# A 256-point Fourier transform along time, split by the parity of the frequency

## Chip, cores and metric

The kernel runs on one core of a Trainium2 chip. The metric is the device time of one execution in microseconds (us); the figure for a kernel is the median of its runs.

## What is computed

The reference is two hybrid transformer blocks over 256 tokens and 2048 channels, everything in float32. The first block projects its input to queries, keys, values, a gate `z`, 1024 Fourier channels `f`, and two wide gates. The queries, keys and values go through a short convolution and a gated delta rule; `f` goes through a two-dimensional Fourier transform, over time and over 128 channels in each of 8 groups; both results are projected up, gated, summed and projected again, and an MLP follows. The second block has a spatial gating, a state space and a cross-attention branch. The change touches only the Fourier branch:

```python
def fourier_branch(f, w_lin):
    b, t, _ = f.shape
    fg = f.astype(jnp.float32).reshape(b, t, N_FOURIER_GROUPS, FOURIER_GROUP_DIM)
    fr = jnp.real(jnp.fft.fft2(fg, axes=(1, 3), norm="ortho"))
    return fr.reshape(b, t, FOURIER_WIDTH).astype(f.dtype) @ w_lin
```

## The kernel before, in words

**Weights as a stream.** All projections are one stream of weight units. A unit is 1 MB: 512 rows by 512 columns of a weight matrix. SyncE loads a unit into one of four `raw` buffers, ScalarE rounds it to a high part `w_hi` (line 805), VectorE subtracts to get the low part `w_lo` (line 1247), and TensorE multiplies it with the activations in 24 matmuls of 512 columns (lines 2052 to 2054: high times high, low times high, high times low). A chunk is 512 output columns, 4 units long in this part. When it is complete, ScalarE empties its two PSUM banks (line 892).

**What sets the order.** The table that `schedule()` builds puts every other step at a place of the stream: each unit has a place behind its first half and one behind its second half, and every engine runs through the same table. Nothing is reordered at run time; an engine that has to wait holds up what stands behind it. TensorE issues its small steps between the halves of units.

**The Fourier branch.** The first 8 units (numbers 0 to 7, two chunks) make `f`: ScalarE empties them to `f_rows`, 2 tiles of 128 time steps by 1024 channels, the first chunk behind unit 4, the second behind unit 7. Step `fourier(g)`, g from 0 to 8, stands behind unit 8 + g. On TensorE it has two parts:

- the time stage of group g (line 2163): for each of the two time tiles a matmul with the group's 128 channels as stationary operand and 512 columns of the constant `dft` (256 cosines and 256 sines) as moving operand, summed in one bank. ScalarE copies the bank to `fp` (line 940).
- the channel stage of group g - 1 (lines 2157 and 2158): the 128-point cosine matrix times the 256 cosine columns of `fp`, plus the negative sine matrix times its 256 sine columns. ScalarE and VectorE split the result into `b_hi` and `b_lo` (lines 936 and 1457), the operand of the projection `w_fourier` much later.

These matmuls take float32 operands, while those of the stream take rounded ones.

**Around it.** Between units 8 and 16 stand also the steps `scalars` (decay rates), `decays` (line 2143), and the convolution of the first half of the queries: `conv_in` behind unit 12 (transposes on line 2176, then VectorE), `conv_silu` behind unit 14 (ScalarE, lines 958 and 964), `conv_norm` behind unit 15 (TensorE, line 2184, reading `squares`). GpSimd has nothing before unit 16 but two small memsets of `padT` (lines 1123 and 1124), which line 949 on ScalarE needs behind unit 12.

Of the kernel before, what the change touches and what calls it, by code (L numbers as in the profile page):

```python
# [18 lines left out]
ALU = mybir.AluOpType  # L19
ACT = mybir.ActivationFunctionType  # L20
AX = mybir.AxisListType

P = 128
T = 256
NT = T // P
D = 2048
KD = D // P
W = 1024
KW = W // P
HD = 128  # L30
NW = 512
# [5 lines left out]
EARLY = 2  # L37
EPS = 1e-6
NPIECE = 8
LEVELS = (1, 2, 4, 8, 16, 32)  # L40
MAGIC = 12582912.0
TWO_PI = (6.28125, 0.0019340515136718750, 1.2556659146e-06)
# [38 lines left out]
INDEX = {(c[0], c[1]): i for i, c in enumerate(CHUNKS)}  # L81
FIRST = list(np.cumsum([0] + [c[2] for c in CHUNKS]))
FIRST = [int(f) for f in FIRST]
# [5 lines left out]
def emptied(i, by):  # L89

    return EMPTIED[2 * i + (by == "dve")]
# [29 lines left out]
def mask_constants():  # L121

    r, c = np.meshgrid(np.arange(P), np.arange(P), indexing="ij")
    same = r // 64 == c // 64
    out = {"ident": r == c, "ones": r >= 0, "LE": same & (r <= c), "GE": same & (r >= c),
           "GT": same & (r > c), "LT": same & (r < c), "causal": r <= c,
           "chunk": np.concatenate([r // 64 == 0, r // 64 == 1], 1)}
    half = slice(0, 64)
    packed = lambda m: np.concatenate([m[half, half], m[half, half]], 0)
    lower = [(r // (2 * s) == c // (2 * s)) & (r // s % 2 == 1) & (c // s % 2 == 0) for s in LEVELS]  # L130
    out["upto"] = np.concatenate([packed(r <= c), packed(r >= c), packed(r <= c)], 1)
    out["unit"] = packed(r == c)
    out["level"] = np.concatenate([packed(x) for m in lower for x in (m.T, m)] +
                                  [packed(lower[0]), packed(lower[0].T)], 1)
    out = {k: v.astype(np.float32) for k, v in out.items()}
    t = np.arange(T)
    a = 2 * np.pi * np.outer(t, t) / T
    cs = np.concatenate([np.cos(a), np.sin(a)], 1) / np.sqrt(T)
    d = np.arange(P)
    b = 2 * np.pi * np.outer(d, d) / P  # L140
    dft = np.concatenate([cs.reshape(NT, P, 2 * T)[0], cs.reshape(NT, P, 2 * T)[1],
                          np.cos(b) / np.sqrt(P), -np.sin(b) / np.sqrt(P)], 1)
    return out, dft.astype(np.float32)


# [16 lines left out]
def schedule():  # L162
# [5 lines left out]
    put = lambda slot, *step: put_at(2 * slot + 1, *step)  # L168
    f = end("w_f", 1)
# [2 lines left out]
    put(f + 4, "decays")  # L172
    for g in range(9):
        put(f + g, "fourier", g)
    for half in (0, 1):
        for x, name in enumerate(("w_q", "w_k")):
            at = 2 * end(name, half) + 1
            put_at(at, "conv_in", half, x, 0)
            put_at(at + 2, "conv_in", half, x, 1)
            put_at(at + 4, "conv_silu", half, x)  # L180
            put_at(at + 6, "conv_norm", half, x)
            if x:
                put_at(at + 8, "conv_root", half)
        at = end("w_v", half)
        steps = delta_steps(half)
        places = 2 * ((end("w_q", 1) - 4 if half == 0 else end("w_gate_a", 3) - 1) - at) - 1
        for i, step in enumerate(steps):
            put_at(2 * at + 1 + i * places // len(steps), *step)
# [4 lines left out]
    at = 2 * end("w_gate_a", 3) - 1  # L193
# [15 lines left out]
    f = end("w_dn_up", 3)  # L209
# [9 lines left out]
    a = end(f"w_mlp_down{NPIECE - 1}", 3)  # L219
# [4 lines left out]
    p = NPIECE - 1  # L224
# [8 lines left out]
    a = end("w2_bx", 1) + 1  # L233
# [14 lines left out]
    a = max(a + 12, end("w2_xg", 1) + 1)  # L248
# [10 lines left out]
    for k in range(12):  # L259
        j, n = (0, 2, 1)[(k - 2) // 4], (k - 2) % 4  # L260
# [54 lines left out]
def build(nc, t_in, out, old, new):  # L315

    with ExitStack() as ctx:
# [43 lines left out]
        def region(name, kb, shape, dt=F32):  # L361
            assert dr + kb * KB + int(np.prod(shape[1:])) * 4 <= 52984 * 4, name
            return at(name, dr + kb * KB, shape, dt)
# [11 lines left out]
        f_rows = region("f_rows", 48, [P, NT, W])  # L375
# [1 line left out]
        stage = region("stage", 56, [P, 4, NW])  # L377
        gate_in = region("gate_in", 56, [P, 2, NT, NW])
        work_b = at("work_b", bb + 16 * KB, [P, 8, NW])
        dft = region("dft", 40, [P, 1280])  # L380
        fp = region("fp", 36, [P, 2, NW])
        padT = at("padT", bb + 16 * KB, [P, 4, 260])
        convT = at("convT", bb + 16 * KB + 4160, [P, 4, T])
# [411 lines left out]
        def _(act):  # L795
# [137 lines left out]
            def fourier(g):  # L933
                if g >= 1:
                    act.wait_ge(pe_done, me.at(f"fourier{g}.out"))
                    act.activation(b_hi[0][:, g - 1, :], bank_of("f_out", g)[:, 0:T], ACT.Copy)\
                        .then_inc(act_done, me.done(f"fourier{g}.hi"))
                if g < 8:
                    act.wait_ge(pe_done, me.at(f"fourier{g}.time"))
                    act.activation(fp[:, g % 2, :], bank_of("f_time", g), ACT.Copy)\  # L940
                        .then_inc(act_done, me.done(f"fourier{g}.P"))

            def conv_in(half, x, part):
# [169 lines left out]
        def _(pool):  # L1113
            me = Side("pool", pool, done, old, new)

            def pads(half):
# [6 lines left out]
                pool.memset(padT[:, :, 0:2], 0.0).then_inc(pool_done, me.done())  # L1123
                pool.memset(padT[:, :, 258:260], 0.0).then_inc(pool_done, me.done("pad0" if half == 0 else "pad1"))

            def key_rows(half):
                pool.wait_ge(pe_done, me.at("fourier8.out"))
                pool.wait_ge(act_done, me.at("fourier7.P"))
                pool.memset(o_rows[:, :, 4 * half:4 * half + 4, :], 0.0).then_inc(pool_done, me.done(f"o_zero{half}"))
# [88 lines left out]
            def ssm_small(part):  # L1218
                if part != 2:
# [7 lines left out]
                pool.memset(c_out[:, :, :, :], 0.0).then_inc(pool_done, me.done("c_out.zero"))  # L1227

            steps = {"conv_in": lambda half, x, part: pads(half) if (x, part) == (0, 0) else None,
                     "key_rows": key_rows, "gram": gram, "decay": decay, "turn": turn, "solve_x": solve_x,  # L1230
                     "scan_new": scan_new, "ssm": ssm, "sg_norm": sg_norm, "ssm_small": ssm_small}
            for n in range(UNITS):
                if not LOOP0 <= n < LOOP0 + LOOP_UNITS:
# [750 lines left out]
        def _(pe):  # L1984
# [4 lines left out]
            def take_bank(tag, j, reader):  # L1989

                turn_of_banks[0] += 1
                return this_bank((turn_of_banks[0] - 1) % 4, tag, j, reader)
# [155 lines left out]

            def fourier(g):
                if g == 0:  # L2150
                    pe.wait_ge(act_emptied, emptied(INDEX[("w_f", 1)], "act"))
                    pe.wait_ge(loaded["dft"], 16)
                if g >= 1:
                    pe.wait_ge(act_done, me.at(f"fourier{g - 1}.P"))
                    b = take_bank("f_out", g, f"fourier{g}.lo")
                    x = fp[:, (g - 1) % 2, :]
                    pe.matmul(b[:, 0:T], dft[:, 1024:1152], x[:, 0:T], start=True, stop=False)
                    pe.matmul(b[:, 0:T], dft[:, 1152:1280], x[:, T:2 * T], start=False, stop=True)\
                        .then_inc(pe_done, me.done(f"fourier{g}.out"))
                if g < 8:  # L2160
                    b = take_bank("f_time", g, f"fourier{g}.P")
                    for t in range(NT):
                        ins = pe.matmul(b, f_rows[:, t, g * P:(g + 1) * P], dft[:, t * NW:(t + 1) * NW],  # L2163
                                        start=t == 0, stop=t == 1)
                    ins.then_inc(pe_done, me.done(f"fourier{g}.time"))

            def conv_in(half, x, part):
# [357 lines left out]
```

## Time and profile before

| | us |
|---|---|
| median of 3 runs | 2503.02 |
| lowest, highest | 2501.32, 2507.14 |
| profiled execution | 2503.86 |
| its span, first to last instruction | 2501.9 |
| TensorE busy with matmuls in it | 2447.2 (98%) |
| VectorE, ScalarE, GpSimd busy | 1529.7, 1032.3, 267.5 |

A float32 matmul appears in the profile as two rows, one for each of two passes, each with a weight load of its own (PEld): the 16 matmuls of line 2163 are 32 rows. The recorded lengths of successive passes overlap (four of 592 ns on line 2163 take 1.88 us together); what a pass takes out of the engine's time is read from the chain of waits, where the pieces follow each other without overlap.

### The profile page before, as it was taken

The page shows a single profiled execution, that of the slowest core. Times are in us where ns is not written, and L with a number is a line of the kernel's source. Part 1 is how long each engine was busy: PE and PEld are TensorE (multiplying, and loading weights), DVE is VectorE, ACT ScalarE, POOL GpSimd, SP SyncE. Part 2 cuts the span into 40 slices and gives each one's busy share as a digit, 9 for nine tenths or more (in the row PEclk, how much of TensorE's full clock was granted, in tenths as well). Part 3 has the DMA queues.
Part 4 walks back from the last instruction along what each step waited for, and adds up shares of the span by engine and source line. Part 5 has one row for each costly group of instructions (what it writes and reads, how often), then busy time and mean ns, then how long its engine had stood idle before and what let it go on. Part 6 is the DMA issues. An engine that isn't in the chain of part 4 may idle for free.

```text
span 2501.9 us, 31868 instructions
## 1 busy us (share of the span) xinstructions
PE 2447.2 (98%) x13450; PEld 1998.2 (80%) x13450; DVE 1529.7 (61%) x1525; ACT 1032.3 (41%) x859; POOL 267.5 (11%) x222
## 2 busy tenths in 40 slices
PE   7999999999999999999999999999999999999898
PEld 6788888877788888887888888877777777888776
DVE  6365456556667455455445566789999964445564
ACT  4454345323334434433444434343344444543242
POOL 0002200210000000000000000055555200000000
PEclk9999999999999999999999999999999999999999
DMA  6343444346654555455555556665555566565453
GB/s 245 128 149 122 138 175 169 120 135 235 251 197 167 185 188 192 178 196 184 190 185 192 191 201 201 224 229 193 200 191 189 194 260 218 186 233 221 194 224 137
DMA packets 83661, 475.72 MB, mean 190 GB/s; under 512 B 8640, under 2 KB 8768, under 8 KB 31808
## 3 DMA queue, kind: packets, MB, share of 16 engines
q1 hardware_dynamic: 83520, 473.64, 53.1%
q8 instruction: 112, 1.84, 0.3%
q14 instruction: 29, 0.24, 0.0%
HBM read 450.54 MB, written 23.07 MB: 189 GB/s over the span
## 4 chain that ended last, share of the span: by engine, by line
PE 89%; DMA 5%; DVE 3%; ACT 2%; issue 1%; SPq 0%; DVEq 0%; ACTq 0%
PE acc L2052 27%; PE acc L2054 26%; PE acc L2053 26%; DMA raw<-in_w 4%; PE banks L2210 3%; PE banks L2063 1%; PE banks L2266 1%; ACT w_hi L805 1%; DMA spilled<-stage 1%; DVE w_lo L1247 1%; PE banks L2333 1%; PE banks L2346 1%; PE banks L2163 1%; DVE y_rows L1429 0%; DVE gate_in L1417 0%
## 5 line engine op out<-in xcount | busy, mean ns | idle before, releaser
L1247 DVE TENSOR_TENSOR w_lo<-raw,w_hi 128x2048 fp32r<-128x2048 f32 x394 | 907.1, 2305 | 633.4 <-ACT w_hi L805 632.1
L805 ACT ACTIVATE w_hi<-raw 128x2048 fp32r<-128x2048 f32 x394 | 751.9, 1914 | 660.5 <-DMA raw<-in_w 658.5
L2052 PE MATMUL acc<-w_hi,a_hi 128*128 128x512 f32 x2112 | 844.8, 400 | 27.7 <-DVE w_lo L1247 15.7
L2054 PE MATMUL acc<-w_hi,a_lo 128*128 128x512 f32 x2112 | 825.3, 391 | 0.0
L2053 PE MATMUL acc<-w_lo,a_hi 128*128 128x512 f32 x2112 | 825.1, 391 | 0.0
L2052 PEld LDWEIGHTS acc<-w_hi,a_hi 128*128 128x128 f32 x2112 | 397.7, 188 | 133.4 <-issue 28.9
L2054 PEld LDWEIGHTS acc<-w_hi,a_lo 128*128 128x128 f32 x2112 | 397.4, 188 | 85.5
L2053 PEld LDWEIGHTS acc<-w_lo,a_hi 128*128 128x128 f32 x2112 | 398.1, 189 | 79.7 <-issue 1.4
L2052 PE MATMUL acc<-w_hi,b_hi 128*128 128x512 f32 x928 | 364.6, 393 | 0.0
L2054 PE MATMUL acc<-w_hi,b_lo 128*128 128x512 f32 x928 | 361.8, 390 | 0.0
L2053 PE MATMUL acc<-w_lo,b_hi 128*128 128x512 f32 x928 | 361.4, 389 | 0.0
L2054 PEld LDWEIGHTS acc<-w_hi,b_lo 128*128 128x128 f32 x928 | 174.3, 188 | 36.7
L2053 PEld LDWEIGHTS acc<-w_lo,b_hi 128*128 128x128 f32 x928 | 174.6, 188 | 35.5
L2052 PEld LDWEIGHTS acc<-w_hi,b_hi 128*128 128x128 f32 x928 | 174.6, 188 | 35.1
L1227 POOL MEMSET c_out<- 128x2048 f32 x1 | 1.8, 1812 | 1042.7 <-DMA spilled<-stage_b 1042.7
L892 ACT ACTIVATE stage<-acc,stats 128x512 f32<-128x512 f32 x72 | 45.6, 686 | 126.9 <-PE acc L2054 122.2
L1403 DVE TENSOR_TENSOR x_rows<-x_rows,acc 128x512 f32<-128x512 f32 x72 | 46.2, 682 | 38.5 <-PE acc L2054 38.5
L1197 POOL TENSOR_TENSOR rot<-pow_a,pow_b 128x256 f32<-128x256 f32 x32 | 47.6, 1487 | 177.7 <-DVE s_out L1838 132.3
L1824 DVE TENSOR_TENSOR_SCAN prod<-rad,prod 128x256 f32<-128x256 f32 x64 | 55.7, 928 | 0.6
L833 ACT ACTIVATE a_hi<-ts 128x512 fp32r<-128x512 f32 x28 | 17.7, 631 | 88.5 <-DVE ts L1274 88.5
L2052 PE MATMUL acc<-w_hi,m_hi 128*128 128x512 f32 x128 | 50.6, 395 | 0.0
L2053 PE MATMUL acc<-w_lo,m_hi 128*128 128x512 f32 x128 | 50.5, 395 | 0.0
(349 smaller groups left out, 1673.9 us busy)
## 6 DMA issues: line engine op xcount, KB each, us to landing
raw<-in_w SPq DMA_DIRECT2D x396, 1024.0 KB, 4.8
spilled<-stage SPq DMA_DIRECT2D x72, 256.0 KB, 5.8
gate_in<-spilled SPq DMA_DIRECT2D x20, 512.0 KB, 4.0
x_rows<-in_x SPq DMA_DIRECT2D x4, 512.0 KB, 9.9
x_rows<-in_x SPq DMA_DIRECT2D x1, 2048.0 KB, 10.4
mem_rows<-in_mem SPq DMA_DIRECT2D x2, 1024.0 KB, 5.5
spilled<-stage_b SPq DMA_DIRECT2D x8, 256.0 KB, 5.9
out<-y_rows SPq DMA_DIRECT2D x4, 512.0 KB, 2.7
```

The costliest lines, as they stand in the source:

```text
L805: act.activation(w_hi[:, n % HIGH, :], raw[:, n % RAW, :], ACT.Copy)\
L892: act.activation(dst, src, func, scale=rms(norm, t)).then_inc(act_emptied, 1)
L1197: pool.tensor_tensor(c_[:, g], pa[0][:, g], pb[0][:, g], ALU.mult).then_inc(pool_done, me.done())
L1247: dve.tensor_tensor(w_lo[:, n % RAW, :], raw[:, n % RAW, :], w_hi[:, n % HIGH, :].bitcast(F32), ALU.subtract).then_inc(lo_split, 1)
L1403: ins = dve.tensor_tensor(x_rows[:, t, cs], x_rows[:, t, cs], src, ALU.add)
L1824: dve.tensor_tensor_scan(pr[z + 1][:, g], r_, pr[z][:, g], 0.0, ALU.mult, ALU.add)\
L2052: pe.matmul(o, hi[:, tk], wh, start=first, stop=False)
L2053: pe.matmul(o, hi[:, tk], wl, start=False, stop=False)
L2054: ins = pe.matmul(o, lo[:, tk], wh, start=False, stop=last)
L2063: ins = pe.transpose(b[:, q * P:(q + 1) * P], src(q), ident)
L2163: ins = pe.matmul(b, f_rows[:, t, g * P:(g + 1) * P], dft[:, t * NW:(t + 1) * NW], start=t == 0, stop=t == 1)
L2210: ins = pe.matmul(b[rs, cs], lhs[rs, cs], rhs(k, rs), start=True, stop=True)
```

## The change

The time stage uses that a transform of 256 points at even frequencies is one of 128 points of the sum of the two halves of time, and at odd frequencies one of 128 points of their difference; and since the input is real, that 65 of the frequencies of each parity are enough, the others being mirror images. GpSimd makes sum and difference in a new step `fold`, one for each chunk of `f`, into a new buffer `folded`. TensorE then does one matmul of 130 columns (65 cosines, 65 sines) for each parity. ScalarE's copy to `fp` is 260 columns wide and interleaves the parities, so that `fp` holds frequencies 0 to 129 in order, cosines first. The channel stage makes frequencies 0 to 128 with two matmuls of 129 columns, and 129 to 255 with two of 127 columns that read columns 127 to 1 of `fp` backwards, the sine part with the opposite sign. `dft` shrinks from 1280 to 644 columns.

```diff
--- before.py
+++ after.py
@@ -37,6 +37,7 @@
 EARLY = 2
 EPS = 1e-6
 NPIECE = 8
+HF = 65
 LEVELS = (1, 2, 4, 8, 16, 32)
 MAGIC = 12582912.0
 TWO_PI = (6.28125, 0.0019340515136718750, 1.2556659146e-06)
@@ -133,13 +134,14 @@
     out["level"] = np.concatenate([packed(x) for m in lower for x in (m.T, m)] +
                                   [packed(lower[0]), packed(lower[0].T)], 1)
     out = {k: v.astype(np.float32) for k, v in out.items()}
-    t = np.arange(T)
-    a = 2 * np.pi * np.outer(t, t) / T
-    cs = np.concatenate([np.cos(a), np.sin(a)], 1) / np.sqrt(T)
+    half = np.arange(T // 2)
+    time = []
+    for parity in range(2):
+        a = 2 * np.pi * np.outer(half, 2 * np.arange(HF) + parity) / T
+        time += [np.cos(a) / np.sqrt(T), np.sin(a) / np.sqrt(T)]
     d = np.arange(P)
     b = 2 * np.pi * np.outer(d, d) / P
-    dft = np.concatenate([cs.reshape(NT, P, 2 * T)[0], cs.reshape(NT, P, 2 * T)[1],
-                          np.cos(b) / np.sqrt(P), -np.sin(b) / np.sqrt(P)], 1)
+    dft = np.concatenate(time + [np.cos(b) / np.sqrt(P), -np.sin(b) / np.sqrt(P), np.sin(b) / np.sqrt(P)], 1)
     return out, dft.astype(np.float32)
 
 
@@ -172,6 +174,8 @@
     put(f + 4, "decays")
     for g in range(9):
         put(f + g, "fourier", g)
+    put(FIRST[1], "fold", 0)
+    put(f - 1, "fold", 1)
     for half in (0, 1):
         for x, name in enumerate(("w_q", "w_k")):
             at = 2 * end(name, half) + 1
@@ -377,7 +381,8 @@
         stage = region("stage", 56, [P, 4, NW])
         gate_in = region("gate_in", 56, [P, 2, NT, NW])
         work_b = at("work_b", bb + 16 * KB, [P, 8, NW])
-        dft = region("dft", 40, [P, 1280])
+        dft = region("dft", 40, [P, 4 * HF + 3 * P])
+        folded = region("folded", 8, [P, 2, W])
         fp = region("fp", 36, [P, 2, NW])
         padT = at("padT", bb + 16 * KB, [P, 4, 260])
         convT = at("convT", bb + 16 * KB + 4160, [P, 4, T])
@@ -937,7 +942,9 @@
                         .then_inc(act_done, me.done(f"fourier{g}.hi"))
                 if g < 8:
                     act.wait_ge(pe_done, me.at(f"fourier{g}.time"))
-                    act.activation(fp[:, g % 2, :], bank_of("f_time", g), ACT.Copy)\
+                    by = lambda order: "p (r z m) -> p r z m" if order else "p (z m r) -> p r z m"
+                    act.activation(fp[:, g % 2, 0:4 * HF].rearrange(by(0), r=2, z=2),
+                                   bank_of("f_time", g)[:, 0:4 * HF].rearrange(by(1), r=2, z=2), ACT.Copy)\
                         .then_inc(act_done, me.done(f"fourier{g}.P"))
 
             def conv_in(half, x, part):
@@ -1122,6 +1129,13 @@
                     pool.wait_ge(act_done, me.at("scan0.3.vnew"))
                 pool.memset(padT[:, :, 0:2], 0.0).then_inc(pool_done, me.done())
                 pool.memset(padT[:, :, 258:260], 0.0).then_inc(pool_done, me.done("pad0" if half == 0 else "pad1"))
+
+            def fold(n):
+                cs = slice(n * NW, (n + 1) * NW)
+                pool.wait_ge(act_emptied, emptied(INDEX[("w_f", n)], "act"))
+                for r, op in enumerate((ALU.add, ALU.subtract)):
+                    pool.tensor_tensor(folded[:, r, cs], f_rows[:, 0, cs], f_rows[:, 1, cs], op)\
+                        .then_inc(pool_done, me.done(f"fold{n}"))
 
             def key_rows(half):
                 pool.wait_ge(pe_done, me.at("fourier8.out"))
@@ -1227,7 +1241,7 @@
                 pool.memset(c_out[:, :, :, :], 0.0).then_inc(pool_done, me.done("c_out.zero"))
 
             steps = {"conv_in": lambda half, x, part: pads(half) if (x, part) == (0, 0) else None,
-                     "key_rows": key_rows, "gram": gram, "decay": decay, "turn": turn, "solve_x": solve_x,
+                     "key_rows": key_rows, "gram": gram, "decay": decay, "turn": turn, "solve_x": solve_x, "fold": fold,
                      "scan_new": scan_new, "ssm": ssm, "sg_norm": sg_norm, "ssm_small": ssm_small}
             for n in range(UNITS):
                 if not LOOP0 <= n < LOOP0 + LOOP_UNITS:
@@ -2148,20 +2162,24 @@
 
             def fourier(g):
                 if g == 0:
-                    pe.wait_ge(act_emptied, emptied(INDEX[("w_f", 1)], "act"))
                     pe.wait_ge(loaded["dft"], 16)
                 if g >= 1:
                     pe.wait_ge(act_done, me.at(f"fourier{g - 1}.P"))
                     b = take_bank("f_out", g, f"fourier{g}.lo")
                     x = fp[:, (g - 1) % 2, :]
-                    pe.matmul(b[:, 0:T], dft[:, 1024:1152], x[:, 0:T], start=True, stop=False)
-                    pe.matmul(b[:, 0:T], dft[:, 1152:1280], x[:, T:2 * T], start=False, stop=True)\
+                    at = 4 * HF
+                    cos, neg, sin = (dft[:, at + P * i:at + P * (i + 1)] for i in range(3))
+                    pe.matmul(b[:, 0:129], cos, x[:, 0:129], start=True, stop=False)
+                    pe.matmul(b[:, 0:129], neg, x[:, 130:259], start=False, stop=True)
+                    pe.matmul(b[:, 129:256], cos, x[:, 127:0:-1], start=True, stop=False)
+                    pe.matmul(b[:, 129:256], sin, x[:, 257:130:-1], start=False, stop=True)\
                         .then_inc(pe_done, me.done(f"fourier{g}.out"))
                 if g < 8:
+                    pe.wait_ge(pool_done, me.at(f"fold{g // 4}"))
                     b = take_bank("f_time", g, f"fourier{g}.P")
-                    for t in range(NT):
-                        ins = pe.matmul(b, f_rows[:, t, g * P:(g + 1) * P], dft[:, t * NW:(t + 1) * NW],
-                                        start=t == 0, stop=t == 1)
+                    for r in range(2):
+                        c = slice(2 * HF * r, 2 * HF * (r + 1))
+                        ins = pe.matmul(b[:, c], folded[:, r, g * P:(g + 1) * P], dft[:, c], start=True, stop=True)
                     ins.then_inc(pe_done, me.done(f"fourier{g}.time"))
 
             def conv_in(half, x, part):
```

On TensorE, behind unit 9, where `fourier(1)` stands, the rows were (`banks` is the PSUM bank that is written; of its sources, `fp` and `f_rows` are the data and `dft` the constants):

```order
305 L2157 MATMUL banks<-fp,dft 128x256 [waits dve_done,act_done]
306 L2158 MATMUL banks<-fp,dft 128x256
307 L2163 MATMUL banks<-dft,f_rows 128x512 [waits act_done]
308 L2163 MATMUL banks<-dft,f_rows 128x512
309 L2052 MATMUL acc<-w_hi,a_hi 128x512 [waits lo_split]
```

and are now:

```order
305 L2172 MATMUL banks<-fp,dft 128x129 [waits dve_done,act_done]
306 L2173 MATMUL banks<-fp,dft 128x129
307 L2174 MATMUL banks<-fp,dft 128x127
308 L2175 MATMUL banks<-fp,dft 128x127
309 L2182 MATMUL banks<-dft,folded 128x130 [waits act_done,pool_done]
310 L2182 MATMUL banks<-dft,folded 128x130
311 L2066 MATMUL acc<-w_hi,a_hi 128x512 [waits lo_split]
```

Four matmuls became six, and the first of the time stage waits for GpSimd as well.

GpSimd's own order began, before (the row ISA is GpSimd's set-up ahead of its first arithmetic instruction):

```order
6 L1123 MEMSET padT 128x4x2 [waits act_done]
7 L1124 MEMSET padT 128x4x2
8 L1129 MEMSET o_rows 128x2x512 [waits act_done,pe_done]
9 L1140 ISA
10 L1140 TENSOR_TENSOR work_b<-small,sc 128x256 [waits pe_done,dve_done]
```

and begins now:

```order
6 L1137 ISA
7 L1137 TENSOR_TENSOR folded<-f_rows 128x512 [waits act_emptied]
8 L1137 TENSOR_TENSOR folded<-f_rows 128x512
9 L1137 TENSOR_TENSOR folded<-f_rows 128x512 [waits act_emptied]
10 L1137 TENSOR_TENSOR folded<-f_rows 128x512
11 L1130 MEMSET padT 128x4x2 [waits act_done]
12 L1131 MEMSET padT 128x4x2
```

The memsets of `padT` stand behind the two folds, and so behind the emptying of the second chunk of `f`.

## Rows read from the trace of the kernel before

**Rows 1.** The page: busy time of the engines, and shares of the chain by engine.

```profile
PE 2447.2 (98%) x13450; PEld 1998.2 (80%) x13450; DVE 1529.7 (61%) x1525; ACT 1032.3 (41%) x859; POOL 267.5 (11%) x222
...
PE 89%; DMA 5%; DVE 3%; ACT 2%; issue 1%; SPq 0%; DVEq 0%; ACTq 0%
```

**Rows 2.** Busy time by stage: stretch, its length, PE, PEld, DVE, ACT, POOL, clock, DMA.

```profile
76.00:147.00 71.00, 71.00 (x312) 54.15 (x311) 31.98 (x44) 35.26 (x44) 0.21 (x1) 1.00 0.34 120
760.00:1560.00 800.00, 795.13 (x3588) 657.94 (x3587) 430.48 (x331) 338.14 (x262) 0.00 (x0) 1.00 0.54 190
```

**Rows 3.** Chain of waits, 99.9 to 115 us: start, length, what (passes).

```profile
100.19 0.43 PE banks L2157 x2
100.62 0.43 PE banks L2158 x2
101.05 1.72 PE banks L2163 x4
102.77 0.23 PE acc L2052
...
108.25 0.79 PE banks L2143 x8
...
111.80 1.72 PE banks L2163 x4
113.51 0.87 PE banks L2176 x8
```

**Rows 4.** TensorE's groups by line and shape, 70 to 150 us: count, busy, mean ns.

```profile
L2163 PE MATMUL banks<-dft,f_rows 128*128 128x512 f32 x32 | 15.0, 592 | 0.0
```

**Rows 5.** Timeline of ScalarE and VectorE, 51 to 61 us, and TensorE's one wait there.

```profile
51.80 1.24 ACT L892 ACTIVATE f_rows<-acc,stats 128x512 f32<-128x512 f32 x2
51.93 2.29 DVE L1247 TENSOR_TENSOR w_lo<-raw,w_hi 128x2048 fp32r<-128x2048 f32 x1 [1.95 <-ACT w_hi L805]
...
54.28 0.50 PE L2052 MATMUL acc<-w_hi,a_hi 128*128 128x512 f32 x1 [0.66 <-DVE w_lo L1247]
54.88 4.49 DVE L1247 TENSOR_TENSOR w_lo<-raw,w_hi 128x2048 fp32r<-128x2048 f32 x2 [0.65 <-ACT w_hi L805]
```

**Rows 6.** A GpSimd addition of 512 columns: count, length min/median/max in ns.

```profile
L1207 POOL TENSOR_TENSOR rot<-rot,ptmp x16: 1298/1589/3267, 1647.2 to 1966.8; 128x512 f32<-128x512 f32 x16
```

**Rows 7.** Timeline of VectorE and GpSimd, 1679.9 to 1684.6 us.

```profile
1679.96 2.28 DVE L1247 TENSOR_TENSOR w_lo<-raw,w_hi 128x2048 fp32r<-128x2048 f32 x1
1680.11 3.27 POOL L1207 TENSOR_TENSOR rot<-rot,ptmp 128x512 f32<-128x512 f32 x1
...
1682.16 1.77 DVE L1817 TENSOR_TENSOR prod<-prod 128x512 f32<-128x512 f32 x1
1683.86 0.68 DVE L1818 TENSOR_TENSOR prod<-prod 128x512 f32<-128x512 f32 x1
```

**Rows 8.** Timeline: second chunk of `f`, first time stage, and what follows fourier(6).

```profile
65.49 1.27 ACT L892 ACTIVATE f_rows<-acc,stats 128x512 f32<-128x512 f32 x2 [5.01 <-PE acc L2054]
...
76.21 1.88 PE L2163 MATMUL banks<-dft,f_rows 128*128 128x512 f32 x4
...
114.05 1.08 ACT L949 ACTIVATE padT<-banks 128x512 f32<-128x512 f32 x2
...
133.56 1.06 ACT L964 ACTIVATE squares<-qT 128x1024 f32<-128x1024 f32 x1
...
138.43 1.84 PE L2184 MATMUL banks<-small,squares 128*128 128x1 f32 x16
```

**Rows 9.** Weight loads of line 2163 (ns); DMA issues: count, size, us to landing.

```profile
L2163 PEld LDWEIGHTS banks<-dft,f_rows x32: 188/190/192, 76.0 to 137.6; 128*128 128x128 f32 x32
...
raw<-in_w SPq DMA_DIRECT2D x396, 1024.0 KB, 4.8
...
dft<-in_dft SPq DMA_DIRECT2D x1, 640.0 KB, 16.5
```

**Rows 10.** ScalarE's copy of the time stage: count, length min/median/max in ns.

```profile
L940 ACT ACTIVATE fp<-banks x8: 597/599/604, 78.1 to 138.6; 128x512 f32<-128x512 f32 x8
```

## The prediction, made before the changed kernel ran

> **What bounds the kernel now.** I read the busy times first: TensorE has matmuls for 2447.2 us, 98% of the span, and 89% of the chain that ended last runs through it [rows 1]. That is an average, so the table by stage comes next, for the stretch of the Fourier steps, 76 to 147 us. There TensorE is busy for 71.00 of 71.00 us, VectorE for 32, ScalarE for 35, GpSimd for 0.21, and the DMA engines for 0.34 of their time [rows 2]. The granted clock reads 1.00 there, so TensorE is at the upper of its two levels, 2.4 GHz. What is taken from TensorE's queue in this stretch comes off the end, unless a supplier is late instead. Third, the chain of waits gives what each Fourier step takes out of TensorE's time [rows 3]; the groups by line give how many there are [rows 4].
>
> **The time stage, the part that gains.** One group is now two float32 matmuls of 512 columns, four passes, 1.72 us in the chain [rows 3], or 0.43 us a pass; 32 passes in all [rows 4]. After the change a group is two matmuls of 130 columns, each again two passes with its own weight load. The nearest row is the transposes of line 2176: eight float32 passes of 128 columns, every one with its own weight load, 0.87 us, 0.109 us a pass [rows 3]. By columns a pass of 512 would shrink to 0.43 x 130 / 512 = 0.109 us as well, and 0.109 x 130 / 128 is 0.110. So a group costs 4 x 0.110 = 0.44 us, 1.28 us less than before, and eight groups save 10.2 us. The bounds: as little as column count allows (0.109, which is the same), and as much as the recorded length of a weight load, 0.188 us [rows 9], a pass; that end is a rival below. I take 0.110, since the transposes are the same kind of pass at almost the same width.
>
> **The channel stage, nearly even.** Two matmuls of 256 columns, four passes, take 0.43 + 0.43 = 0.86 us [rows 3]. Four matmuls of 129, 129, 127 and 127 columns are eight passes over the same 512 columns: 8 x 0.109 = 0.87 us. Cost 0.01 a group, 0.1 us over eight. Half of these columns are read backwards. No row shows TensorE reading with any step but forward. From below the price is nothing; from above I take the slowest plain reading of four-byte elements in the rows, GpSimd's 1.30 us for 512 elements [rows 6], 2.5 ns each: a reversed pass of 127 columns would take 0.32 instead of 0.108 us, 0.21 more, and for 32 such passes (two matmuls, two passes, eight groups) 6.8 us. I take nothing, since TensorE's own passes are the nearest row and the column order is all that differs; the upper end is a rival.
>
> **The folds.** Four GpSimd instructions of 128x512 at about 1.30 us [rows 6], 5.2 us, all beside other work. The first pair may start when the first chunk of `f` is emptied, 51.80 + 1.24 = 53.0 us [rows 5]; even after 3 us of waiting it is done by 59, and its reader, the first time stage, comes at 76.2 [rows 8]. The second pair may start at 65.49 + 1.27 = 66.8 [rows 8], and group 4 comes at 111.8 [rows 3]. Price on the path: nothing, with 17 and about 40 us to spare. Behind the second pair GpSimd has the memsets of `padT`, which move from 50 to about 70 us; ScalarE needs them at 114 [rows 8]. If the folds' cover were gone, the price would be their length, 2.6 us a pair.
>
> **The rest.** The copy to `fp` took 0.60 us for 512 columns [rows 10] and reads 260 now, written with a step of two. Its reader comes a unit later, 24 matmuls of 0.23 us [rows 3] or 5.5 us; even at twice its length it is no price. The constants shrink from 640 [rows 9] to 644 x 4 x 128 bytes, 322 KB. They are first read at 76 us, so the gain lies between nothing and 318 KB's part of the 4.8 us in which a weight unit of 1024 KB lands [rows 9], 1.5 us, if a weight load stood in line behind them. I take nothing, since line 805 and not a load is what the start waits for [rows 5].
>
> **What is late next.** A unit with its Fourier step takes 5.5 + 2.6 = 8.1 us and will take 6.8. The stream's demand rises from 120 to 120 x 8.1 / 6.8 = 143 GB/s; the long loop runs on 190 GB/s with TensorE busy for 795 of 800 us [rows 2]. So weights arrive in time. The closest supplier is ScalarE's `squares`, done at 134.6 and read at 138.4 [rows 8], 3.8 us to spare. Both hang on fourier(6), and between them lies one more step, fourier(7), that gets 1.3 us shorter: 2.5 us remain.
>
> **Sum.** 8 x 1.28 - 0.1 = 10.1 us. The profiled execution took 2503.86, which gives 2493.7; it lies 0.84 us above the median of 2503.02, which gives 2492.9. I say 2493.
>
> **Rivals.**
>
> *Weight loads set the pace.* With passes a quarter as long, a load can no longer hide behind the pass before it. If each pass took the 0.188 us of a recorded load [rows 9], a group would be 12 x 0.188 = 2.26 us against 2.58 before, 0.32 saved, 2.6 in all: 2500.4, no change that can be told. Against it: the transposes run at 0.109 a pass, and line 2143, whose passes have 8 columns, at 0.79 / 8 = 0.099 [rows 3], so the part of a load that can't be hidden is below 0.1 us. The Trainium skill, TensorE: Matmul & The Clock Gate, section Back-to-back issue gap, says that in a stream of loads and matmuls the spacing is set by both, and that a 128-column matmul there took 81 ns where the columns alone make 56. By that rule, in its proportion 81/56, the twelve short passes of a group would each take about 0.158 us and the group 1.89, an estimate by that page that would put the kernel at some 2497.5. The rows of this trace say otherwise. Chance 0.05.
>
> *Backwards is slow.* With the upper bound above, 6.8 us are given back: 2499.8, no change. This goes on to the other side: the saving is used up at 10.1 / 32 = 0.32 us more for each reversed pass, four times its 0.108, and at 0.47 more the kernel is slower by over 0.2%. At six times (0.65 us, 0.54 more) it gives back 17.3 us: 2510. For it speaks only that no row shows such a read; against it, that the stream's matmuls take 512 columns in 0.23 us and a float32 pass takes 128 in 0.109 [rows 3], so that these passes ask for their operand at half the speed at which the engine is seen to be fed. Chance 0.09: 0.03 for a mild form that leaves over 5 us of gain, 0.04 for about even, 0.02 for slower.
>
> *The folds hold up VectorE.* VectorE and GpSimd shut each other out in places: a GpSimd addition that began 0.15 us into a weight split took 3.27 instead of 1.30 us, and VectorE's next instruction 1.77 instead of 0.68 [rows 7]. At 54.28 TensorE waits for just such a split [rows 5]. It begins at 51.93, 1.1 us ahead of the earliest fold, so it should run undisturbed; the two splits behind it begin at 54.88 and the first is needed some 5.5 us after 54.28, at 59.8. Even with both instructions of the pair ahead of it (54.2 + 2.6 + 2.3 = 59.1) it is in time. If the fold comes first after all, TensorE waits up to 2.6 us more: 2495.5. The Trainium skill, SBUF — State Buffer, section Who interferes with whom, states this as an exclusive lock between a VectorE instruction with two SBUF inputs and a GpSimd instruction that reads SBUF, in whose favour the issue order decides; the trace agrees with its 3.27 and 1.77 us. Chance 0.05.
>
> *Gained and lost again.* Something later waits on a thing that does not come earlier; I found none, since loads, stores and the other engines follow TensorE's progress. At worst all is lost: 2503. Chance 0.02.
>
> **How the numbers follow.** 0.79 stays for the forecast. A measurement of this kernel can tell 0.2%, 5 us, from no change. Faster by more: forecast 0.79, folds 0.05, mild backwards 0.03, and 0.01 of the weight loads' part, 0.88. No change: 0.04 + 0.04 + 0.02 = 0.10. Slower: 0.02. The range: at the low end 2493 less 1.5 us for the constants and less 1.7, by which the lowest run lies under the median, 2490; at the high end the folds' 2495.5 and a few us of the runs' own scatter (the highest lies 4 above the median), 2498. What lies above, some 0.1, is left out.
>
> **What would show it.** Right: in the chain, the time stage as 4 pieces in 0.44 us and the channel stage as 8 in 0.87; the first time stage at the same time as before, within 1 us; line 2184, before at 138.4, near 128.2; from there on the same gaps as before. Wrong: backwards matmuls whose spacing exceeds that of the forward ones; idle time of TensorE ahead of a time stage, released by GpSimd; a longer wait at 54 us; line 2184 waiting for `squares`; or a stage behind 147 us that is longer by what the Fourier steps saved.

## The result: 17 us less, 7 more than forecast

In the first series of runs the changed kernel took 2487.35 us (median of 4 runs, 2486.48 to 2488.96) beside 2505.05 us for the kernel before (4 runs): ratio 0.9931, 95% interval 0.9918 to 0.9943. A second series gave 2487.11 (6 runs) against 2504.07 (11 runs): 0.9929, 0.9916 to 0.9942. So the change is worth about 17 us. The direction was forecast, the size was not: 2493.0 with a range of 2490 to 2498.

The page of the changed kernel, profiled at 2487.28 us, in the lines that answer to [rows 1] and its line of the queue that fetches instructions:

```profile
PE 2436.7 (98%) x13482; PEld 1998.1 (80%) x13482; DVE 1534.7 (62%) x1525; ACT 1031.0 (41%) x859; POOL 273.6 (11%) x226
...
q8 instruction: 94, 1.54, 0.2%
...
PE 86%; DMA 5%; DVE 4%; ACT 2%; issue 2%; SPq 0%; DVEq 0%; ACTq 0%
```

The same line of the kernel before, on its page (packets, MB, share):

```profile
q8 instruction: 112, 1.84, 0.3%
```

TensorE's busy time fell by 10.5 us. That this is near the forecast sum of 10.1 is chance: the stretches below put 8.3 of it into the Fourier steps. This profile's span is 16.5 us shorter, so the other 6.0 are idle time that went. And 18 packets of instructions fewer were fetched, though the program became longer: that is in no term of the sum.

**The stage itself.** The chain of waits of the changed kernel for one group (start, length, what):

```profile
96.29 0.22 PE banks L2172 x2
96.51 0.22 PE banks L2173 x2
96.73 0.22 PE banks L2174 x2
96.96 0.22 PE banks L2175 x2
97.18 0.45 PE banks L2182 x4
```

The time stage is four pieces in 0.45 us (forecast 0.44), the channel stage eight in 0.89 (forecast 0.87), against 1.72 and 0.86 in [rows 3]. Lines 2174 and 2175 read backwards and cost what lines 2172 and 2173 cost. The instructions of a forward line, of a backward line and of the time stage (length min/median/max in ns):

```profile
L2173 PE MATMUL banks<-fp,dft x16: 272/274/275, 82.7 to 137.6; 128*128 128x129 f32 x16
...
L2174 PE MATMUL banks<-fp,dft x16: 273/274/275, 82.9 to 137.8; 128*128 128x127 f32 x16
...
L2182 PE MATMUL banks<-dft,folded x32: 272/276/426, 76.1 to 129.9; 128*128 128x130 f32 x32
```

The folds ran where they were expected, in GpSimd's timeline, and TensorE's wait at 54 us was 0.68 us against 0.66 in [rows 5]:

```profile
52.98 5.56 POOL L1137 TENSOR_TENSOR folded<-f_rows 128x512 f32<-128x512 f32 x2 [52.53 <-ACT f_rows L897]
66.69 2.53 POOL L1137 TENSOR_TENSOR folded<-f_rows 128x512 f32<-128x512 f32 x2 [8.16 <-ACT f_rows L897]
```

The first pair took 5.56 us, over twice the 2.6 of the forecast. Its second fold took 3.35 us, and the two weight splits beside it 2.65 and 3.38 instead of 2.29. So VectorE and GpSimd did hold each other up, as the rival of the folds said; TensorE did not wait for it, busy for all 75.83 us from that wait to the end of the Fourier steps.

**Where the 17 us went.** I cut three profiles of the kernel before and two of the changed one at instructions that both have: the first stream matmul behind the wait at 54 us, the first matmul that reads `squares`, and one group of the transposes of `hidden` in the first round of the long loop and the same group behind its last round. From TensorE's timeline, the changed kernel first:

```profile
54.13 0.50 PE L2066 MATMUL acc<-w_hi,a_hi 128*128 128x512 f32 x1 [0.68 <-DVE w_lo L1261]
...
129.97 1.17 PE L2202 MATMUL banks<-small,squares 128*128 128x1 f32 x10
...
859.59 1.03 PE L2077 MATMUL banks<-small,hidden 128*128 128x128 f32 x8
...
1392.63 1.03 PE L2077 MATMUL banks<-small,hidden 128*128 128x128 f32 x8
```

The kernel before, whose first two cuts are in [rows 5, 8]:

```profile
869.69 1.03 PE L2063 MATMUL banks<-small,hidden 128*128 128x128 f32 x8
...
1406.84 1.03 PE L2063 MATMUL banks<-small,hidden 128*128 128x128 f32 x8
```

| stretch, us | before, three profiles | changed, two profiles | mean difference |
|---|---|---|---|
| start to 54 | 54.28, 54.97, 55.24 | 54.13, 54.53 | -0.5 |
| to `squares` (Fourier steps) | 84.15, 84.19, 84.19 | 75.84, 75.85 | -8.3 |
| to the loop's first round | 731.26, 730.95, 730.83 | 729.62, 728.53 | -1.9 |
| to behind the loop | 537.15, 537.22, 538.75 | 533.04, 533.04 | -4.7 |
| to the end | 1095.06, 1092.77, 1094.39 | 1092.77, 1093.95 | -0.7 |

The differences add up to 16.1 us, while the medians differ by 17.0 and 17.7: these five profiles leave about 1 us out. Three things want a cause: the Fourier stretch gives 8.3 where the passes give 10.1; the loop, which the change does not touch, gives over 4; and the stretch ahead of it some 2.

**The loop.** It runs three times over 32 units. Transposes of `hidden`, half a round apart, in the kernel before:

```profile
958.53 1.03 PE L2063 MATMUL banks<-small,hidden 128*128 128x128 f32 x8
...
1049.37 1.03 PE L2063 MATMUL banks<-small,hidden 128*128 128x128 f32 x8
...
1138.21 1.03 PE L2063 MATMUL banks<-small,hidden 128*128 128x128 f32 x8
```

From 958.53 to 1049.37 are 90.84 us, with a return to the loop's head between; from there to 1138.21 are 88.84, without one. The 2 us stand in the timeline at the return:

```profile
999.38 0.49 PE L2052 MATMUL acc<-w_hi,a_hi 128*128 128x512 f32 x1 [1.70 <-DVE x_rows L1403]
```

TensorE's waits over the whole loop (total, times, longest), first in the kernel before, 810 to 1400 us, then in the changed kernel, 800 to 1390 us, which lacks this one altogether:

```profile
PE acc L2052 <- DVE x_rows L1403: 3.5, 2, 1.8
...
PE banks L2077 <- ACT hidden L897: 1.4, 1, 1.4
```

The page names VectorE's `x_rows` because that ended last, at 999.08. The other suspect is the fetch of instructions: in the second round, 998 to 1177 us, the kernel before fetched

```profile
q8 instruction: 9, 0.15, 0.3%
```

and the changed kernel seven in its first round and none in the second and third. Counted from one return to the next, the kernel before fetched nine in each of its two further rounds: the 18 that its page has more. The trace also times the jump back itself, on TensorE's sequencer (PEldq; length min/median/max in ns; two jumps are taken, the third ends the loop), in the kernel before and in the changed one:

```profile
L578 PEldq COMPARE_BRANCH  x3: 79/5465/5572, 993.6 to 1353.0; - x3
...
L583 PEldq COMPARE_BRANCH  x3: 76/213/240, 983.5 to 1338.8; - x3
```

A jump that is taken lasts 5.5 us before and 0.2 after the change. The sequencer runs ahead of the matmuls (the first jump begins at 993.56 us, the last matmul of its round at 997.29), and so 1.7 and 1.8 us of the two show as idle time of TensorE. Within each long jump one packet of instructions lands, 1.4 us before the jump ends; within the short ones none does.

**Theory:** TensorE's instructions for one round are just small enough to stay where they are held, or just not, by where the first of them lies; the change put some 70 instructions ahead of the loop and moved it to a good place. **Rival:** the loads meet the loop in another phase, since the stage ahead ends 8 us earlier.

**The Fourier stretch.** In the changed kernel's chain the group behind `decays` reads

```profile
106.69 0.79 PE banks L2182 x4
107.49 1.71 PE banks L2194 x8
```

0.79 instead of 0.45 and 1.71 instead of 0.87: the granted clock read 0.50 from 107 to 110 us, the lower of the two levels, with TensorE busy throughout. **Theory:** the 24 passes of `decays`, 8 and 16 columns wide, followed by twelve more short passes and eight transposes, bring it about. (The transposes come too late for that: the clock fell at 106.7 us, within the time stage, and they begin at 107.5.) **Rival:** it came by chance.

### The profile page after: what moved, and what is told of

Read it like the earlier page. It is cut to its first block, busy times and chain, and to the rows that moved or that the text cites. A ratio compares the mean times of both kernels' runs of the same rounds, so it can differ in the third digit from the quotient of the medians.

```text
span 2485.4 us, 31943 instructions
## 1 busy us (share of the span) xinstructions
PE 2436.7 (98%) x13482; PEld 1998.1 (80%) x13482; DVE 1534.7 (62%) x1525; ACT 1031.0 (41%) x859; POOL 273.6 (11%) x226
## 4 chain that ended last, share of the span: by engine, by line
PE 86%; DMA 5%; DVE 4%; ACT 2%; issue 2%; SPq 0%; DVEq 0%; ACTq 0%
PE acc L2066 26%; PE acc L2067 25%; PE acc L2068 25%; DMA raw<-in_w 4%; PE banks L2228 3%; ACT w_hi L810 2%; PE banks L2077 1%; PE banks L2284 1%; DVE w_lo L1261 1%; PE banks L2351 1%; PE banks L2364 1%; DMA spilled<-stage 0%; DVE stats L1311 0%; DVE ts L1288 0%; DVE y_rows L1443 0%
## 5 line engine op out<-in xcount | busy, mean ns | idle before, releaser
L838 ACT ACTIVATE a_hi<-ts 128x512 fp32r<-128x512 f32 x28 | 17.7, 631 | 89.5 <-DVE ts L1288 89.5
```

## Experiments

**1. The kernel before, its loop shifted to the changed kernel's place.** No matmul is added or taken away; TensorE only gets waits that are met at once (nine ahead of a matmul become about four instructions). A place in what follows is the number of instructions of TensorE's queue ahead of the loop, modulo 256; the compiled program gives 138 before, 209 after the change, and 213 here. The 256 fit the trace: the changed kernel's queue has some 24,180 instructions, each counted once, to 94 packets, an estimate of 257 to a packet.

```diff
+                    for extra in range(9):
+                        if n >= EARLY and len(padding) < 162:
+                            padding.append(n)
+                            pe.wait_ge(lo_split, n + 1 - EARLY)
                     pe.matmul(o, hi[:, tk], wh, start=first, stop=False)
```

> The kernel before, with 75 more instructions on TensorE's queue ahead of the long loop (waits for a count that is long reached, in units 2 to 4 of the stream), so that the loop's instructions begin within 4 places of where they begin after the change, modulo 256. No matmul is added or taken away. Theory (the stalls at the loop's two repeats are instruction fetches and hang on where the loop's code begins): the stalls of 1.86 and 1.97 us are gone, the instruction queue moves about 94 packets instead of 112, and the time is 3.8 us below before's, about 2501 where before stands at 2505. Rival (the stalls went because the Fourier stage ended 8 us earlier and the loads met the loop in another phase): stalls and 112 packets as before, no change of time. On the gains at 577 to 660 (1.6 us) and at about 2040 (1.5 us) the theory says nothing; if they too show here, they come from the code's position, and the time falls by up to 3 us more.

Measured: 2497.09 us (6 runs) against 2502.66 (17 runs), ratio 0.9972, interval 0.9960 to 0.9984. The instruction queue and the waits of 810 to 1400 us:

```profile
q8 instruction: 94, 1.54, 0.2%
...
PE banks L2069 <- ACT hidden L892: 1.4, 1, 1.4
```

Both stalls are gone, and the stretch of the loop takes 533.04 us, that of the changed kernel to the last digit. The median fell by 5.6 us, 4.1 of them what the loop gives; the interval allows 4 to 10. Nothing in the Fourier stage was changed, so the rival by phase falls.

**2. The changed kernel, its loop shifted back** (the same waits, 190 instructions, place 143).

> The changed kernel, with 190 more such waits on TensorE's queue in units 2 to 7 of the stream, so that the loop's instructions begin within 5 places of where they begin in the kernel before, modulo 256. Theory (code position): stalls of about 1.9 us return at both repeats of the loop, the instruction queue moves about 112 packets, and the time is 3.8 us above the changed kernel's, about 2491. Rival (phase): no stalls, about 94 packets, 2487.3. By both, the Fourier stage keeps its gain, and the clock still falls near 107 us.

Measured: 2495.69 us (6 runs), ratio to before 0.9966, 0.9952 to 0.9980. The same two views:

```profile
q8 instruction: 113, 1.85, 0.3%
...
PE acc L2072 <- DVE x_rows L1417: 3.7, 2, 2.0
PE banks L2083 <- ACT hidden L897: 1.4, 1, 1.4
```

The stalls are back. The price was larger than expected, 8 us above the changed kernel in the first series: in this profile the loop took 538.95 us, 5.9 more, since behind the first stall the clock also fell (0.57 from 992 to 996 us), and TensorE's wait near 55 us is 1.19 instead of 0.68 us long, 0.5 more (1.17 and 1.19 in the two padded kernels of experiment 4). The rest of the 8 has no cause that is shown.

**3. Only the shorter time stage.** ScalarE writes out the mirrored half, so that the channel stage has its two forward matmuls again and TensorE no more matmuls than before (place 145).

```diff
+                    act.activation(x[:, 130:T], x[:, 126:0:-1], ACT.Copy).then_inc(act_done, me.done())
+                    act.activation(x[:, T + 130:2 * T], x[:, T + 126:T:-1], ACT.Copy, scale=-1.0)\
...
+                    pe.matmul(b[:, 0:T], cos, x[:, 0:T], start=True, stop=False)
+                    pe.matmul(b[:, 0:T], neg, x[:, T:2 * T], start=False, stop=True)\
```

> The changed kernel's folds and short time stage, but the mirrored half of the transform is written out by ScalarE (two more copies a group, one of them with its sign turned), so that the channel stage is two forward matmuls of 256 columns again, as before. TensorE then has no more matmuls than the kernel before, and its loop begins 7 places from where it begins before. Theory (10.2 us are the time stage, what lies above is the loop's code position): the Fourier stretch gains 8 x 1.28, 10.2 us, the stalls of 1.86 and 1.97 us at the loop's repeats and the 112 instruction packets stay, and the time is 10 us below before's. Rival (all of the 17 us follows from the shorter stage): no stalls, 94 packets, 15 to 17 us below. If reading backwards costs anything, this kernel's channel stage is shorter than the changed kernel's 0.88 us; I expect 0.86.

Measured: 2492.10 us (6 runs) against 2504.07, ratio 0.9954, 0.9941 to 0.9968: 12 us, with the 10 expected inside the interval.

```profile
q8 instruction: 112, 1.84, 0.3%
...
PE acc L2071 <- DVE x_rows L1422: 3.4, 2, 1.8
```

With the old place the stalls stay, though the Fourier steps end some 8 us earlier: by that too the rival by phase falls. Its Fourier stretch takes 75.62 us against 75.84: the backward reading and the four extra passes cost 0.2 us in all. This kernel has the forecast's time stage and the loop's old place, and it lands at 2492, near the forecast of 2493. That is in part luck: in its profile the Fourier stretch gives 8.6 and not 10.1 us, since the clock falls here too, and what lies ahead of the loop and behind it gives 3.5 that were not in the sum.

**4. Two other places.** The kernel before with 141 and with 210 instructions more (places 23 and 92).

> The kernel before with 141 instructions more ahead of the loop (the same redundant waits, units 2 to 6), so that the loop begins at another place than in either kernel. Theory: the loop's 1655 instructions are fetched in pieces of 256; from the times of the fetches in the two traces I put the piece boundaries such that the loop touches eight pieces in the kernel before and seven in the changed one, and here seven. So: no stalls at the two repeats, about 94 packets, 4 us below before's. Rival (only the changed kernel's own place is a good one): stalls and 112 packets, no change.

> The kernel before with 210 instructions more ahead of the loop. By the same boundaries the loop touches eight pieces here, as in the kernel before. Theory: stalls of about 1.9 us at both repeats, some 112 packets, and the time of the kernel before within 1 us. Rival (any padding in units 2 to 8 takes the stalls away, or the boundaries lie otherwise): no stalls, 94 packets, 4 us below.

The first has the 94 packets and a single wait in the loop:

```profile
q8 instruction: 94, 1.54, 0.2%
...
PE banks L2069 <- ACT hidden L892: 1.4, 1, 1.4
```

The second:

```profile
q8 instruction: 113, 1.85, 0.3%
...
PE acc L2058 <- DVE x_rows L1403: 3.4, 2, 1.8
```

By packets and stalls both came out as the theory put them: the loop takes 533.04 us at place 23 and 537.05 at 92. By time both missed. The first took 2501.88 us (10 runs; ratio 0.9996, 0.9986 to 1.0006), 1.2 below before's 2503.09 where 4 were expected, and the second 2500.53 (10 runs; 0.9992, 0.9981 to 1.0002), 2.6 below where none was expected; both intervals include no change. So 4 us are gained in the loop of the first and not seen at the end. The stretch behind the loop takes 1097.40 us in its profile and 1092.8 to 1095.1 in the three profiles of before. Against the first of these 2.3 us are lost there: 0.7 in a wait for `pow_b` near 1595 us, 0.7 near 2035, and 1.0 near 2330, where the clock fell. The waits for `w_lo` behind 1400 us are the same 12.9 us in both, and 9.9 in the second padded kernel. Whether the place of the code does that too, or chance, no run settles.

**5. `decays` moved out of the way.** One line, in the changed kernel (run twice) and in the kernel before:

```diff
-    put(f + 4, "decays")
+    put(f + 9, "decays")
```

> The changed kernel with the step decays (24 float32 matmuls of 8 and 16 columns) moved from slot f + 4, where it stands in one row with the Fourier passes of group 4 and eight transposes, to slot f + 9, where TensorE has nothing but the stream. Theory (the granted clock falls at 107 because all the short passes follow each other there): the clock reads 1.00 from 100 to 110 us, eight transposes take 0.87 again instead of 1.71 us, and the time is 1.7 to 1.9 us below the changed kernel's, about 2485.5. Rival (the 24 short passes bring it about wherever they stand): the clock falls behind their new place near 140 us instead, and the time stays at 2487.3.

> The changed kernel with decays at slot f + 9, once more, beside the changed kernel itself. If the fall of the clock near 107 us belongs to the changed kernel and not to one execution: no clock below 1.00 between 100 and 150 us here, and a median 1.7 us below the changed kernel's. If it comes and goes from run to run: the two medians agree within 1 us.

> The kernel before with the same step moved in the same way. The clock read 1.00 in this stretch before, so by the theory there is nothing to gain: within 0.3 us of the kernel before, 2505. If it gets faster by 1 us or more, the move helps for a reason other than the clock.

> The changed kernel once more, for its time beside the others of this call and for a second profile of it. The clock falls near 107 us again if that belongs to the kernel; 94 instruction packets and no stall at the loop's repeats in any case. If the fall is by chance, the clock reads 1.00 here and the Fourier stretch gains 10.1 instead of 8.3 us.

> The kernel before once more, for a second profile of it: stalls of 1.9 us at both repeats of the loop and 112 instruction packets in any case. The clock near 110 us reads 1.00 again if the longer passes keep it up; if its fall is by chance it may read less here.

> The kernel before a third time, for the clock behind the decays: in five profiles with decays in their old slot it has fallen, in two (both of this kernel) it has not. If the long time stage keeps it up, 1.00 again from 100 to 120 us; if it is chance, it may fall here.

The two single runs of the kernel before took 2502.01 and 2505.34 us; their profiles are in the table above. Busy times of 104 to 108 and 108 to 112 us follow; the third figure from the end is the clock. The changed kernel once more:

```profile
104.00:108.00 4.00, 4.00 (x31) 4.00 (x32) 0.05 (x1) 0.66 (x2) 0.00 (x0) 0.82 0.74 266
108.00:112.00 4.00, 4.00 (x20) 3.62 (x20) 1.63 (x5) 2.90 (x4) 0.00 (x0) 0.76 0.00 0
```

With `decays` later:

```profile
104.00:108.00 4.00, 4.00 (x29) 3.66 (x28) 1.06 (x4) 2.56 (x5) 0.00 (x0) 1.00 0.55 197
108.00:112.00 4.00, 4.00 (x20) 3.28 (x19) 4.00 (x9) 1.13 (x1) 0.00 (x0) 1.00 0.17 70
```

The kernel before, padded (experiment 1), in its next 4 us:

```profile
112.00:116.00 4.00, 4.00 (x10) 2.58 (x10) 0.42 (x1) 0.66 (x2) 0.00 (x0) 0.60 0.41 174
```

The clock fell behind `decays` in all four profiles with the short time stage and `decays` in its old slot (the changed kernel twice, experiments 2 and 3); in none of three with `decays` later, the new place included, where the same 24 passes are followed by the stream alone; in none of three of the kernel before; and in one of the three with the long time stage and padding. The moment alone does not decide. From the clock's first fall, at 27 to 30 us, to the cut at 54 us there are 26.0 to 26.6 us in the four with the short time stage that fell; there are 26.2 and 26.5 us in two profiles of the kernel before and 26.1 in one with `decays` later, in which it did not fall. So the fall belongs to the passes of `decays` where they stand among the Fourier steps; the short time stage makes it regular, but the long one does not exclude it. That the row of short passes behind them matters is not shown: the fall begins between 0.3 us ahead of the end of `decays` and 1.1 us behind it, always before the transposes, and in experiments 1 and 3 no pass of fewer than 256 columns lies between. With `decays` later the Fourier stretch (without the 2.58 us of `decays`, which the move takes out of it) takes 71.53 us in both runs of the changed kernel and 81.50 in the kernel before: 9.97 us, 0.13 below the forecast sum.

By the measured time: 2487.97 and 2485.75 us with `decays` later (5 and 6 runs; ratios to before 0.9939 and 0.9927), 2487.11 for the changed kernel in the series of the second, and 2503.05 (11 runs) against 2502.66 in the kernel before (ratio 1.0000, 0.9991 to 1.0009). The 1.7 us are plain in the profile; in the medians they can't be told from nothing. The kernel with `decays` later is the best of the study by its lowest runs (2483.15), not by a margin that the measurement shows.

## Why the prediction missed

**Right.** The price of a pass at 130 columns; the channel stage; backward reading at no cost; the folds beside other work; the start; nothing late behind the fourier steps. The rivals of the weight loads and of backward reading are refused by the rows above. Of the rival of the folds the mechanism came (splits of 2.65 and 3.38 us) and the price did not. The sum of 10.1 us was right for what it summed (9.97).

**Wrong: the step "Sum", by taking the rest of the program as it was** ("from there on the same gaps as before"), in three places.

- *The granted clock.* I read 1.00 off [rows 2] and carried it over to a stretch whose instructions the change makes shorter. It fell from 107 to 110 us and cost 1.7: 8.3 us were left of the 9.97, and the first matmul that reads `squares` came at 129.97 instead of near 128.2.
- *The loop.* I looked for things that might come late, took "busy for 795 of 800 us" as a sign that the weights arrive, and did not ask what the other 4.9 us of [rows 2] were: 3.5 were two stalls put down to `x_rows`. They were fetches of instructions in the jump back to the loop's head, and the change removed them by adding instructions ahead of the loop. This is worth 4.1 us in the loop: 537.01 to 537.22 us in the five profiles with stalls in which the clock did not fall there (538.75 and 538.95 in the two where it did), 533.04 in all six without. It is shown by moving the code alone, both ways and to two further places. The 14 jumps taken in the seven profiles with stalls last 5.4 to 5.7 us, with one packet in each that lands 1.4 us before its end; the 12 of the six others last 0.21 to 0.24 us, without a packet. At the end of the run the 4 us are seen in one of the two padded kernels without stalls (5.6 in experiment 1) and not in the other (1.2 in experiment 4). The Trainium skill, Runtime: NRT & Kernel Launch, section Instruction fetch mechanics, says that TensorE's instruction memory holds 2048 instructions and is refilled in blocks of 256, first in, first out. The loop here has 1655 in the compiled program (the trace has 1654 from one jump to the next); from the times of the fetches I put it across eight blocks in the stalling kernels and seven in the others. The packets agree with that (nine fetched in a further round, or none); why a loop over eight blocks does not stay, no run shows. The same section of the Trainium skill also lets a jump back stall when its target lies outside a window of two blocks; here a jump over six blocks waits for a fetch or not by the loop's place, so the measurement decides against the two blocks for TensorE.
- *Waits ahead of the loop.* Some 1.9 us between 130 and 860. About 0.8 of it is again the clock: after a wait for `x_rows` of 2.2 to 2.4 us it fell in all three profiles of before, and in one of two of the changed kernel. The two rows below show one of each. The rest, about 1.1 us, lies in waits between 577 and 665 us, for weights in the main; what shortened them stays open.

The kernel before, and the changed kernel's second profile, just behind that wait:

```profile
752.00:756.00 4.00, 4.00 (x16) 3.40 (x15) 3.11 (x4) 0.73 (x2) 0.00 (x0) 0.70 0.24 100
```

```profile
743.00:747.00 4.00, 4.00 (x19) 3.30 (x18) 2.87 (x4) 0.97 (x2) 0.00 (x0) 1.00 0.20 82
```

Put together: 8.3 in the Fourier stretch, 4.1 in the loop, 1.9 ahead of it, and 1.8 in places where executions of one kernel differ by as much (0.5 at the start, 0.6 by a fall of the clock in the loop of the third profile of before, 0.7 behind the loop) make 16.1, the difference of the mean spans. So 12.4 us, the Fourier stretch and the loop, have a cause that the runs show; the other 3.7 are in part scatter and in part open. The range failed because its low end held only the constants' load and the runs' scatter, and no case in which the rest of the program gains.

## What to carry to other kernels

A wait that stands at the head of a loop and is charged to work of another engine may be an instruction fetch: look at the length of the loop's jump (here 5.5 against 0.2 us) and at the packets of the instruction queue round by round. A change in how many instructions stand ahead of a loop can then move a stretch that the change does not touch (by 4.1 us here, half of what the Fourier steps gave), so hold the place of the loop constant, or try a padded version, before crediting an edit with the whole difference. And don't carry the clock of a stretch over to its shorter version: it may not hold there, and only a profile of the new version tells.

## What was not expected of the hardware

- A loop of TensorE cost 1.9 to 2.2 us at each return (more where the clock fell behind it), or nothing, by where its code begins: stalls at places 92, 138, 143 and 145 modulo 256, none at 23, 209 and 213.
- The clock fell to 0.50 with TensorE busy for all of a stretch, at or up to 1.1 us behind the end of 24 passes of 8 and 16 columns.
- After equal waits of 2.2 to 2.7 us it fell in some executions and not in others. Each fall costs 1.6 to 1.7 us, and a run has several. They are likely part of the 10 us over which the runs of one kernel are spread: the runs of the kernel before with a mean granted clock of 0.992 or 0.993 took 2505.5 to 2509.2 us, those with 0.997 took 2501.2 to 2502.7.
